# Experts of a two-block network: variance and logits in four row groups, scaled per token, with feature scale and shift on the gathered tokens

**Trace summary.** The page is one execution under the profiler, slowest core; times in us unless marked ns, Lnnn a source line. Parts: engine busy times, 40 slices in busy tenths (PEclk is TensorE's granted clock), DMA queues, the critical chain, the costliest instruction groups (busy, mean ns, idle before and its releaser), DMA issues. The chain is left out here.

```text
span 3523.1 us, 39664 instructions
## 1 busy us (share of the span) xinstructions
PE 3342.2 (95%) x15210; PEld 2389.5 (68%) x15210; DVE 1738.5 (49%) x2508; ACT 672.0 (19%) x1083; POOL 312.2 (9%) x245
## 2 busy tenths in 40 slices
PE   6999997999999999999899999899989998999998
PEld 5888844488887888854478887555755886534342
DVE  5665456366646666348266644424337654311112
ACT  1111015111101111014221101532543001200000
POOL 2111000111100111000111100100330000000000
PEclk9999998999999999999899999999999999999999
DMA  5433221334322433222224331322113233899996
GB/s 134 118 103 102 80 60 36 84 90 119 93 90 75 119 89 108 88 56 56 75 69 119 90 98 39 98 72 78 42 31 90 84 118 117 322 409 410 410 410 267
DMA packets 469519, 453.36 MB, mean 129 GB/s; under 512 B 33866, under 2 KB 418173, under 8 KB 469148
## 3 DMA queue, kind: packets, MB, share of 16 engines
q1 hardware_dynamic: 467312, 449.97, 39.8%
q10 hardware_dynamic: 1452, 1.67, 0.4%
q0 software_dynamic: 640, 0.15, 0.0%
HBM read 445.96 MB, written 5.77 MB: 128 GB/s over the span
## 5 line engine op out<-in xcount | busy, mean ns | idle before, releaser
L465 PE MATMUL psum<-arena 128*128 128x256 f32 x7392 | 1616.9, 380 | 2.3 <-DVE arena L814 2.3
L465 PEld LDWEIGHTS psum<-arena 128*128 128x128 f32 x7392 | 1399.4, 190 | 204.0 <-issue 6.8
L879 DVE TENSOR_TENSOR arena<-arena 128x512 f32<-128x512 f32 (+2 forms) x152 | 97.8, 644 | 601.0 <-PE psum L465 572.6
L2357 PE MATMUL psum<-arena 128*64 128x512 f32 x1536 | 345.3, 599 | 0.8 <-ACT arena L2446 0.8
L354 POOL TENSOR_TENSOR arena<-arena 128x1024 f32<-128x1024 f32 x96 | 180.8, 1905 | 1037.5 <-DVE arena L869 992.2
L2357 PEld LDWEIGHTS psum<-arena 128*64 128x64 f32 x1536 | 106.8, 137 | 232.4 <-issue 231.4
L703 ACT COPY arena<-psum 128x256 f32<-128x256 f32 x104 | 38.9, 374 | 1177.7 <-PE psum L465 1177.7
L1677 PE MATMUL psum<-arena 128*128 128x256 f32 x1120 | 243.0, 379 | 1.4 <-DVE arena L2082 1.4
L1677 PEld LDWEIGHTS psum<-arena 128*128 128x128 f32 x1120 | 211.7, 189 | 32.6 <-DVE arena L2082 1.8
L575 PE MATMUL psum<-arena 128*128 128x512 f32 x416 | 183.1, 595 | 10.0 <-DVE arena L1021 6.3
L869 DVE TENSOR_REDUCE arena<-arena 128x256 f32<-128x2048 f32 x48 | 177.5, 3698 | 0.0
(11 more groups left out here) (422 smaller groups left out, 3024.0 us busy)
## 6 DMA issues: line engine op xcount, KB each, us to landing
arena<-in_w_gate_dram SPq DMA_DIRECT2D x64, 1024.0 KB, 14.4
arena<-in_w_up_dram SPq DMA_DIRECT2D x64, 1024.0 KB, 15.0
arena<-in_w_down_dram SPq DMA_DIRECT2D x64, 1024.0 KB, 17.4
arena<-in_ffn_w_gate_dram SPq DMA_DIRECT2D x88, 512.0 KB, 5.8
arena<-in_ffn_w_up_dram SPq DMA_DIRECT2D x88, 512.0 KB, 7.1
arena<-in_ffn_w_down_dram SPq DMA_DIRECT2D x96, 384.0 KB, 3.8
arena<-in_w_in_dram SPq DMA_DIRECT2D x144, 256.0 KB, 3.2
arena<-in_ada_w_dram SPq DMA_DIRECT2D x48, 512.0 KB, 4.1
```

The source lines that it names most:

```text
L465: mm = pe.matmul(psum[:, b0 + b, c:c + HT], w, right(x), start=(first and c == 0), stop=last, skip_group_check=True)
L879: dve.tensor_tensor(sv[:, 0, :, :], a21, a22, ALU.add)
L2357: mm = pe.matmul(psum[64 * e:64 * e + 64, bank0 + half, :], x[:, k, 64 * e:64 * e + 64], ring[u % SLOTS][:, e, half * 512:(half + 1) * 512 ...
```

**Starting point.**

| what | us |
|---|---|
| time before, median of 3 (lowest, highest) | 3525.61 (3523.49, 3527.37) |
| the profiled execution: its time, its span | 3524.78, 3523.1 |
| first gather on PE: start, length | 3013.64, 7.41 |
| first gate matmul | 3021.88 |
| gather of the third pair on PE, of the fourth | 3111.55, 3173.54 |
| end of the xg copies after the third pair's gather: ACT, DVE | 3119.58, 3119.68 |
| first down matmul after it | 3121.67 |
| last matmul of the pairs | 3504.9 |
| busy over the whole span: PE, DVE, ACT, POOL | 3342.2, 1738.5, 672.0, 312.2 |

**Computes.**

```python
def expert_choice_ffn(xn, router_w, w_gate, w_up, w_down):
    b, n, d = xn.shape
    cap = CAPACITY_FACTOR * n // N_EXPERTS
    logits = jnp.einsum('bnd,de->ben', xn, router_w).astype(jnp.float32)
    aff = jax.nn.softmax(logits, axis=1)
    gate, idx = lax.top_k(aff, cap)
    xg = jax.vmap(lambda xs, ix: xs[ix])(xn, idx)
    hid = jax.nn.silu(jnp.einsum('becd,edf->becf', xg, w_gate)) * jnp.einsum('becd,edf->becf', xg, w_up)
    y = jnp.einsum('becf,efd->becd', hid, w_down) * gate[..., None].astype(xn.dtype)
    scatter = lambda ix, ys: jnp.zeros((n, d), ys.dtype).at[ix.reshape(-1)].add(ys.reshape(-1, d))
    return jax.vmap(scatter)(idx, y)
...
        xf_l = rmsnorm(h, norm2_w[layer]) * (1 + sc2_l) + sh2_l
        h = h + g2_l * expert_choice_ffn(xf_l, *moe_args)
...
    return rmsnorm(h, final_norm_w)
```

**Patch.**

- The variance is no longer a sum spread over all 128 partitions for all 512 tokens: four column groups of PE's array, 32 wide, each take 128 tokens, so PSUM row group g holds tokens 128g to 128g+127. The root and the reciprocal are then of 128 columns; one transpose gives `rstd_tok`, with the tokens on the partitions.
- The logits are made of the unnormed residual in four row groups, each the partial sum over two of the eight feature tiles; a matmul with `same_expert` (1 where the partition modulo 32 is the expert) adds the four and puts the tokens on the partitions at once. There `rstd_tok` scales them and the shift's part is added.
- `res` is put into token order straight away (`res_tok`, two rounds ahead of the variance). ACT makes the gather's input `xf_tok` from it by a scale per token. `xf` and POOL's work on it are gone, and with it half of the rounds of transposes and copies.
- Feature scale and shift are put on the gathered tokens, as they leave PSUM: four instructions of 128 columns on ACT and four on DVE for each pair, in place of one of 512 on each.
- A first root of one column stands ahead of the wait for the variance on ACT.

```diff
@@ -2211,10 +2211,11 @@
-        rstd = place(T)
-        xf = place(KT, T)
+        root = place(128)
+        rstd_tok = place(NT)
+        same_expert = place(32)
+        res_tok = place(NT, D)
         xf_tok = place(NT, D)
-        res_tok = xf.rearrange("p a b -> p (a b)").rearrange("p (t n) -> p t n", n=D)
...
-        w_scaled = place(KT, E)
-        shift_part = place(1)
+        w_scaled = place(KT, 32)
+        logit_part = y[:, 0:T]
...
         def _(pool):
             pool.memset(onesD, 1.0 / 1024)
+            pool.memset(w_scaled, 0.0)
             pool.memset(ones_row, 1.0)
             pool.memset(eps6, 1e-6)
             pool.drain()
             pool.sem_inc(s["consts"], 1)
-            pool.wait_ge(s["rstd_ok"], 1)
-            for k in range(KT):
-                pool.tensor_tensor(xf[:, k, :], res[:, k, :], rstd, ALU.mult).then_inc(s["n_ready"], 1)
 
         @block.tensor
...
@@ -2295,46 +2294,50 @@
             pe.wait_ge(s["consts"], 1)
 
 
+            def to_rows(rounds):
+
+                for r in rounds:
+                    if r >= 2:
+                        pe.wait_ge(s["tok_ok"], r - 1)
+                    for k in range(4):
+                        out = psum[:, 6 + r % 2, k * 128:(k + 1) * 128]
+                        if r < 2 * NT:
+                            mm = pe.transpose(out, res[:, 4 * (r % 2) + k, (r // 2) * 128:(r // 2 + 1) * 128], ident)
+                        else:
+                            col = mod[:, 40 + 4 * (r % 2) + k, 0:1]
+                            mm = pe.matmul(out, col.to_broadcast([128, 128]), ident, start=True, stop=True)
+                    mm.then_inc(s["tok_tr"], 1)
+
+            to_rows(range(2))
             for k in range(KT):
                 pe.wait_ge(s["sq_dve" if k % 2 else "sq_act"], k // 2 + 1)
-                mm = pe.matmul(psum[:, 5, :], onesD, squares[:, k, :], start=(k == 0), stop=(k == KT - 1))
+                for g in range(4):
+                    mm = pe.matmul(psum[32 * g:32 * g + 32, 5, 0:128], onesD[:, 0:32],
+                                   squares[:, k, g * 128:g * 128 + 128], start=(k == 0), stop=(k == KT - 1))
             mm.then_inc(s["var_done"], 1)
             pe.wait_ge(s["ws_ready"], 1)
+            for j in range(2):
+                for g in range(4):
+                    mm = pe.matmul(psum[32 * g:32 * g + 32, 2, :], w_scaled[:, 4 * j + g, :], res[:, 4 * j + g, :],
+                                   start=(j == 0), stop=(j == 1))
+            mm.then_inc(s["part_done"], 1)
             for k in range(KT):
-                pe.matmul(psum[0:E, 3, 0:1], w_router[:, k, :], mod[:, 24 + k, 0:1],
-                          start=(k == 0), stop=(k == KT - 1))
-            for k in range(KT):
-                mm = pe.matmul(psum[0:E, 2, :], w_scaled[:, k, :], res[:, k, :],
+                mm = pe.matmul(psum[:, 3, 0:E], mod[:, 24 + k, 0:1].to_broadcast([128, 128]), w_router[:, k, :],
                                start=(k == 0), stop=(k == KT - 1))
-            mm.then_inc(s["lt_done"], 1)
-            pe.wait_ge(s["lg_ok"], 1)
+            mm.then_inc(s["shift_done"], 1)
+            pe.wait_ge(s["root_ok"], 1)
+            pe.transpose(psum[:, 1, 0:128], root, ident).then_inc(s["root_tr"], 1)
+            pe.wait_ge(s["part_ok"], 1)
             for t in range(NT):
-                mm = pe.transpose(psum[:, 4, t * E:(t + 1) * E], logits_row[:, t * 128:(t + 1) * 128],
-                                  ident[0:E, 0:E])
+                mm = pe.matmul(psum[:, 4, t * E:(t + 1) * E], logit_part[:, t * 128:(t + 1) * 128],
+                               same_expert[:, 0:E], start=True, stop=True)
             mm.then_inc(s["logit_done"], 1)
+            to_rows(range(2, 4))
             pe.wait_ge(s["aff_ok"], 1)
             for t in range(NT):
                 mm = pe.transpose(psum[0:E, 0, t * 128:(t + 1) * 128], aff[:, t, :], ident)
             mm.then_inc(s["affT_done"], 1)
-            for r in range(2 * NT):
-                pe.wait_ge(s["xf_ready"], 4 * (r % 2) + 4)
-                if r >= 2:
-                    pe.wait_ge(s["tok_ok"], r - 1)
-                for k in range(4):
-                    mm = pe.transpose(psum[:, 6 + r % 2, k * 128:(k + 1) * 128],
-                                      xf[:, 4 * (r % 2) + k, (r // 2) * 128:(r // 2 + 1) * 128], ident)
-                mm.then_inc(s["tok_tr"], 1)
-            for r in range(2 * NT, 4 * NT + 2):
-                pe.wait_ge(s["tok_ok"], r - 1)
-                for k in range(4):
-                    out = psum[:, 6 + r % 2, k * 128:(k + 1) * 128]
-                    if r < 4 * NT:
-                        t = r // 2 - NT
-                        mm = pe.transpose(out, res[:, 4 * (r % 2) + k, t * 128:(t + 1) * 128], ident)
-                    else:
-                        col = mod[:, 40 + 4 * (r % 2) + k, 0:1]
-                        mm = pe.matmul(out, col.to_broadcast([128, 128]), ident, start=True, stop=True)
-                mm.then_inc(s["tok_tr"], 1)
+            to_rows(range(4, 2 * NT + 2))
             pe.wait_ge(s["slot_ok"], 1)
             for t in range(NT):
                 mm = pe.transpose(psum[:, 1, t * E:(t + 1) * E], slot_rows[:, t * 128:(t + 1) * 128],
...
             pe.wait_ge(s["hot_ok"], 1)
-            pe.wait_ge(s["tok_ok"], 4 * NT + 2)
+            pe.wait_ge(s["tok_ok"], 2 * NT + 2)
+            pe.wait_ge(s["xf_ok"], NT)
...
@@ -2421,29 +2425,41 @@
             for k in range(0, KT, 2):
                 act.activation(squares[:, k, :], res[:, k, :], ACT.Square).then_inc(s["sq_act"], 1)
             act.wait_ge(s["consts"], 1)
+            act.activation(root[:, 0:1], eps6, ACT.Sqrt)
+            act.drain()
             act.wait_ge(s["var_done"], 1)
-            act.activation(rstd, psum[:, 5, :], ACT.Sqrt, bias=eps6).then_inc(s["std_ready"], 1)
+            act.activation(root, psum[:, 5, 0:128], ACT.Sqrt, bias=eps6).then_inc(s["std_ready"], 1)
+            act.wait_ge(s["part_done"], 1)
+            act.copy(logit_part, psum[:, 2, :]).then_inc(s["part_ok"], 1)
+
+            def rows_out(rounds):
+                for r in rounds:
+                    act.wait_ge(s["tok_tr"], r + 1)
+                    to = res_tok[:, r // 2, :] if r < 2 * NT else gate_row
+                    act.copy(to[:, (r % 2) * 512:(r % 2 + 1) * 512], psum[:, 6 + r % 2, :]).then_inc(s["tok_ok"], 1)
+
+            rows_out(range(2))
             act.wait_ge(s["aff_sub"], 1)
             act.activation(aff, aff, ACT.Exp).then_inc(s["aff_exp"], 1)
-            for k in range(KT):
-                act.wait_ge(s["n_ready"], k + 1)
-
-                act.activation(xf[:, k, :], xf[:, k, :], ACT.Identity, bias=mod[:, 24 + k, 0:1],
-                               scale=nscale[:, k:k + 1]).then_inc(s["xf_ready"], 1)
-            for r in range(2 * NT):
-                act.wait_ge(s["tok_tr"], r + 1)
-                act.copy(xf_tok[:, r // 2, (r % 2) * 512:(r % 2 + 1) * 512], psum[:, 6 + r % 2, :])\
-                   .then_inc(s["tok_ok"], 1)
-            for r in range(2 * NT, 4 * NT + 2):
-                act.wait_ge(s["tok_tr"], r + 1)
-                to = res_tok[:, r // 2 - NT, :] if r < 4 * NT else gate_row
-                act.copy(to[:, (r % 2) * 512:(r % 2 + 1) * 512], psum[:, 6 + r % 2, :]).then_inc(s["tok_ok"], 1)
+            rows_out(range(2, 2 * NT))
+            act.wait_ge(s["rstd_ok"], 1)
+            act.drain()
+            for t in range(NT):
+                act.activation(xf_tok[:, t, :], res_tok[:, t, :], ACT.Copy, scale=rstd_tok[:, t:t + 1])\
+                   .then_inc(s["xf_ok"], 1)
+            rows_out(range(2 * NT, 2 * NT + 2))
 
             def halves(v):
                 return v.rearrange("p k c -> p (k c)")
 
+            def gathered():
+                for k in range(4):
+                    last = act.activation(xg[:, k, :], psum[:, 4, k * 128:(k + 1) * 128], ACT.Identity,
+                                          bias=mod[:, 24 + k, 0:1], scale=nscale[:, k:k + 1])
+                last.then_inc(s["xg_act"], 1)
...
@@ -2455,7 +2471,7 @@
                    .then_inc(s["silu_ok"], 1)
                 if more:
                     act.wait_ge(s["gather_done"], q + 2)
-                    act.copy(halves(xg[:, 0:4, :]), psum[:, 4, :]).then_inc(s["xg_act"], 1)
+                    gathered()
                 act.wait_ge(s["hT_done"], q + 1)
                 act.copy(halves(hidT[:, 0:4, :]), psum[:, 0, :]).then_inc(s["hT_act"], 1)
 
@@ -2479,28 +2495,33 @@
             scale2 = mod[:, 32:40, 0:1].rearrange("p k w -> p (k w)")
             dve.scalar_tensor_tensor(out=nscale, in0=scale2, scalar=1.0, in1=params[:, 72:80],
                                      op0=ALU.add, op1=ALU.mult)
-            dve.wait_ge(s["router_in"], 16)
-            dve.drain()
-            dve.tensor_tensor(w_scaled, w_router, nscale.unsqueeze(2).to_broadcast([128, KT, E]), ALU.mult)\
-               .then_inc(s["ws_ready"], 1)
```

(41 more changed lines are left out.)

**Forecast.** The prediction took one dependent chain in the experts' opening (variance, logits, softmax, top-k, first gather) to set the time. Its terms, -8.8 + 2.8 + 0.45 = -5.5 us, gave 3520.0 us from 3525.6, range 3515.5 to 3524.0.

**Effect.** The kernel needs nearly the same time, 0.21% less.

| what | before | changed |
|---|---|---|
| time, median (lowest to highest), us | 3525.64 (3523.48 to 3528.32), 12 runs | 3517.89 (3516.27 to 3520.09), 12 runs |
| ratio, 95% interval | | 0.9979 [0.9972, 0.9987] |
| span of the profiled execution | 3523.1 | 3517.1 |
| start of the experts' program | 2970.59 | 2971.88 |
| its end of the subtraction, from that start | 22.24 | 11.06 |

The changed kernel is 7.75 us faster by the medians, 0.22%. The profiled executions differ by 6.0 us only because the programs ahead of the experts happened to take 1.3 us longer in the changed kernel's; within the experts' program the difference is 7.35 us up to the first gate matmul and nothing after it.

What follows compares the result with a forecast made beforehand.

Steps and rivals of the forecast that it cites:

- Within 0.2%: Whole kernel: the outcome that its time stays within 0.2% of the kernel before, given a chance of 0.60.
- The subtraction ends 8.8 us sooner: Experts' opening, PE chain before the softmax: DVE's subtraction ends near 2984.0 instead of 2992.83, 8.8 us sooner.
- PE idles 14 us ahead of the gather, and the gather pays 2.8 us: First gather: PE idles some 14 us before it, so it starts at 1.2 GHz, costing 2.8 us.
- The eviction in four pieces adds 0.45 us once: First gather's eviction from PSUM: four pieces in place of one add 0.45 us.
- In later pairs it hides: Later pairs: hidT's copy starting 0.5 us later hides within 1.1 us of slack before the down matmuls.
- The sum: Whole kernel: -8.8 opening, +2.8 gather clock, +0.45 eviction, together -5.5 us, from 3525.6 to 3520.0 us.
- the variance term: Experts' opening, variance on PE: 64 instructions at the lower clock level, 4.2 us, ending at 2977.8.

**Why the prediction was right, and by how much its steps missed.**

**Direction and size.** 3520.0 us was forecast, in a range from 3515.5 to 3524.0, and a 0.33 chance of more than 0.2%; the kernel took 3517.89 us against 3525.64, 0.22% faster. "Within 0.2%" was held likelier, and the median came out just beyond it; the interval of the ratio, 0.9972 to 0.9987, holds both.

**The main cause.** The gain is the shorter chain of TensorE ahead of the softmax. In the profiled executions the end of the softmax's subtraction moved from 22.24 to 11.06 us after the start of the experts' program. The logits' end moved from 19.0 to 7.1 us, and the steps from there to the subtraction took 4.0 us in place of 3.2. Variance and logits, 10.2 and 7.03 us of matmuls before, took 2.36 and 1.89 us in four column groups. The reciprocal of the root took 0.95 us in place of 3.35, but in both kernels it ended about 2 us ahead of the work that the chain waited for; had it still taken 3.35 us in the changed kernel, the chain would be some 0.4 us longer (an estimate: its start at 2977.69 plus 3.35, against root's transpose at 2980.67). With both sets of groups undone and all else of the change kept, the subtraction ended at 23.4 us and the kernel took 3527.83 us, not faster than the one before (3524.45 beside it). With the groups alone and the old way into token order it took 3518.52 us: 5.9 us of gain. In single profiled executions, undoing the logits' groups alone put the gather's start 5.4 us later, and undoing the variance's groups as well another 6.5.

**"The subtraction ends 8.8 us sooner": too small.** It was 11.2 us in the profiled execution and 9.8 us in a second one. The mis-sized term is the variance: 4.2 us were forecast, as 64 matmul instructions wholly at the lower clock, each twice the 33 ns that such instructions took in earlier programs. In the first execution the clock rose within it and it took 2.36 us. In the second the clock stayed at 0.50 through it, and it took 3.64 us, 57 ns each and not 66, so even at the lower clock the term was 0.6 us too large. The rest is luck with the clock: of the six profiled executions that have the variance's groups, four took 3.64 us and two 2.36 and 2.44. The other terms held: shift and root's transpose 2.0 us (2.1 forecast), logit matmuls 0.8 (1.0), four DVE operations 1.1 (1.2), the logits' groups 1.7 to 1.9 (1.9).

**"PE idles 14 us ahead of the gather, and the gather pays 2.8 us": right in mechanism, and shown in the traces; the size varies.** PE had no work for 11.2 us, then 0.6 us of transposes and a wait of 1.4 us, and the first gather then took 10.16 us in place of 7.41, +2.75 us; in a second execution 9.23 us, +1.8. The weight loads that now run beside the gather were the rival reason for a slow gather. With 112 transposes put in so that PE had work up to the gather, it took 7.41 us at a granted clock of 1.00 with a DMA share of 0.56 beside it; with the logits' groups undone it took 9.30 us at 0.79 with no DMA at all. So it is the clock, after PE's idle stretch. How much the added transposes give the whole kernel is not settled: the medians differ by 1.7 us with overlapping intervals.

**"The eviction in four pieces adds 0.45 us once": 0.77.** From the gather's end to the first gate matmul it was 0.83 us before and 1.60 after: ACT's four pieces of 128 columns take 1.50 us together, where one of 512 took 0.59.

**"In later pairs it hides": right.** The copies of the transposed hidden rows start up to 0.5 us later and still end 0.7 us ahead of the down matmuls, since TensorE has the selector's matmuls in between. From the first gate matmul to the end it is 501.22 us before and 501.28 after.

**The sum.** Measured to the first gate matmul: -11.2 for the subtraction, +0.3 from there to the gather's start (the transposes of the affinities took 1.04 us in place of 0.62 at the lower clock), +2.75 for the gather, +0.77 for its eviction: -7.35 us, beside -7.75 by the medians. The forecast of -5.5 missed mainly by the variance term.

**What the forecast did not see: the two halves need each other.** The sum had the token-order part only as a cost (+3.3 us), and by itself it is one: with both sets of groups undone the kernel was 3.6 us slower up to the first gate matmul by the trace and 3.4 us by the medians, whose interval just includes no difference. But without it the groups do not give their full gain. With the old path kept, 18 rounds of transposes and copies stood ahead of the slots' transposes in TensorE's order, and the first gather started 38.6 us after the program's start in place of 32.2. That path cost 6.4 us there and spared 3.5 (a gather of 7.41 us, and 0.83 us from its end to the first gate matmul). So the token-order part is worth 2.9 us on top of the groups by the traces and 1.8 us by the medians, a difference within their intervals.

**What to carry to other kernels.**

Before shortening a chain, list every other queue of work that ends shortly before the point where it is joined: here the copies into token order ended 1.2 us ahead of the gather, so for the full gain of a chain shortened by 11 us they had to be shortened too. A matmul on the chain with at most 32 output rows is a candidate for column groups when its inputs are independent or its partial sums can be added by a matmul that replaces work already there, as the one on the logits replaced four transposes here. When work leaves TensorE ahead of a burst, read the granted clock of the burst and count what the lower level costs it: here 1.8 to 2.75 us of the 9.8 to 11.2 that the chain saved.

**What the runs showed of the hardware.**

- Four column groups, 32 columns of the array each, ran side by side: 16 float32 instructions of 512 columns in 1.89 us against 7.03 us in one group, a factor of 3.7. The Trainium skill, "TensorE: Matmul & The Clock Gate", Part 3 (packing small matmuls), says that outputs placed at different 32-partition strips run concurrently, with 2.38 times for three such tiles; the trace agrees that they run concurrently, with 3.7 times for four.
- Transposes alone held TensorE's clock at its higher level: 1.00 over 11.9 us in which TensorE did almost nothing else but 102 transposes of 128 columns (11.29 us busy). The same page of the Trainium skill, Part 4 (PE-mode transpose), says that the full clock doesn't engage for transpose mode; for these float32 transposes the measurement says otherwise, and it decides: they kept the clock at its higher level.
- Two executions of the changed kernel differed in when the clock rose: in the opening 3.9 us after the program's start in one and 6.7 us in the other, and the first gather took 10.16 and 9.23 us. In the second execution the subtraction ended 1.4 us later, and the shorter gather won back 0.9 us.
- A fall of the clock can come after the work has begun again: with 84 transposes added ahead of the gather, and 0.42 us of work in the 4.25 us that followed, the gather started at 1.00, went to 0.50 one microsecond later and back to 1.00 after some three more.
